# Host-packed weight rows of 8 or 16 KB in a two-layer hybrid trunk

### What is the reference?

```python
D_MODEL, SEQ, DEPTH, N_EXPERTS, D_EXPERT = 1024, 256, 2, 32, 256
for l in range(DEPTH):
    h = rmsnorm(x, norm_mix_g[l])
    proj = h @ w_in[l]                       # 1024 x 3232
    q_c, kv_c, k_r, u, gates = jnp.split(proj, COL_SPLITS, axis=-1)
    y_attn = mla_branch(q_c, kv_c, k_r, cos, sin, ..., w_uq[l], w_ukv[l], ..., w_attn_proj[l])
    y_ssm = s5_branch(u, ..., w_glu[l])
    g = jax.nn.sigmoid(gates).reshape(bsz, seq, N_BRANCH, D_MODEL)
    x = x + (g[:, :, 0, :] * y_attn + g[:, :, 1, :] * y_ssm) @ w_out[l]
    h = rmsnorm(x, norm_ffn_g[l])
    x = x + hier_moe(h, ...)                 # below
# hier_moe, t = h as (256, 1024), combine nonzero for 2 experts of a token:
for e in range(N_EXPERTS):
    hidden = jax.nn.silu(t @ w_exp_gate[e]) * (t @ w_exp_up[e])
    out = out + (hidden @ w_exp_down[e]).astype(jnp.float32) * combine[:, e:e + 1]
```

### What does the change do?

The host lays the large weights out anew: the rows that a partition receives in one load stand side by side in memory. Five arrays (w_mixing, w_narrow, w_keys, w_gate_up, w_down) replace the nine weight arrays. The loads keep their order, buffers, sizes, semaphores and waits, with these exceptions: the load of w_in's 160 narrow columns and of w_uq is now one array cut into two equal halves, where it was one load for each of the two; and gate and up come from one array. In a load of the mixing weights a partition's piece was 4 or 2 rows of 2 or 4 KB (8 rows of 640 bytes for the narrow columns), and is one of 8 KB (7 KB for the narrow ones; 8 KB and two of 4 KB for the very first block). In a load of gate, up or down a partition's piece was 4 rows of 4 KB (2 rows in a half load of down), and is one of 16 KB (8 KB in a half load). The layout inside the on-chip buffers is the same. No compute engine's instructions are touched. The loop that is skipped unless an expert has over 32 tokens is changed in the same way and not shown.

```diff
-        w_in = t["w_in"].rearrange("l (c p) n -> l p c n", c=KC)
-        w_uq = t["w_uq"].rearrange("l (p c) n -> l p c n", c=QC)
-        w_ukv = t["w_ukv"].rearrange("l (p c) n -> l p c n", c=KVC)
-        w_ap = t["w_attn_proj"].rearrange("l (c p) n -> l p c n", p=P)
-        w_glu = t["w_glu"].rearrange("l (c p) n -> l p c n", p=P)
-        w_out = t["w_out"].rearrange("l (c p) n -> l p c n", c=KC)
-        w_gate = t["w_exp_gate"].rearrange("l (q e) (p c) n -> (l q) p e (c n)", e=QUAD, c=KC)
-        w_up = t["w_exp_up"].rearrange("l (q e) (p c) n -> (l q) p e (c n)", e=QUAD, c=KC)
-        w_down = t["w_exp_down"].rearrange("l (q e) (p c) n -> (l q) p e (c n)", e=QUAD, c=2)
+        mixing, narrow, w_ukv = t["w_mixing"], t["w_narrow"], t["w_keys"]
+        w_gate_up, w_down = t["w_gate_up"], t["w_down"]
...
-                def load_a(a, dst0, src0, dst1, src1):
+                def load_a(a, dst=None, src=None):
...
-                    sp.dma_start(dst0, src0).then_inc(loaded_a[s], 16)
-                    sp.dma_start(dst1, src1).then_inc(loaded_a[s], 16)
-
-                def load_a_cols(a, w, c0):
-                    v = slotA_kc(a)
-                    load_a(a, v[:, 0:KC // 2, :], w[:, 0:KC // 2, c0:c0 + 512],
-                           v[:, KC // 2:KC, :], w[:, KC // 2:KC, c0:c0 + 512])
+                    if src is None:
+                        dst, src = slotA(a), mixing[l, a - (a > A_TAIL)]
+                    n = dst.shape[-1] // 2
+                    for half in (slice(0, n), slice(n, 2 * n)):
+                        sp.dma_start(dst[:, half], src[:, half]).then_inc(loaded_a[s], 16)
...
-                load_a(A_TAIL, wtail, layer_at["in"][:, :, 512:U0], wuq, layer_at["uq"])
+                load_a(A_TAIL, tail_uq, narrow[l])
...
-                    for u, w in enumerate((w_gate, w_up)):
+                    for u in range(2):
...
-                        sp.dma_start(gate_up_unit(k)[:, :, u, :], w[lq, :, :, c:c + D]).then_inc(gate_up_loaded[k], 16)
+                        part = slice(u * A_SIZE, (u + 1) * A_SIZE)
+                        sp.dma_start(gate_up_rows(k)[:, part], w_gate_up[lq, c, :, part]).then_inc(gate_up_loaded[k], 16)
...
-                        sp.dma_start(ringB[:, 2 * k:2 * k + 2, :].rearrange("p s (e n) -> p (s e) n", e=2),
-                                     w_down[lq, :, :, c:c + D]).then_inc(down_loaded[k], 16)
+                        sp.dma_start(ringB[:, 2 * k:2 * k + 2, :].rearrange("p s n -> p (s n)"), w_down[lq, c]).then_inc(down_loaded[k], 16)
...
+    narrow = np.concatenate([in_chunks(w_in[:, :, 512:U0]), a["w_uq"].reshape(DEPTH, P, -1)], 2)
+    split = lambda w: w.reshape(DEPTH * NQUAD, QUAD, P, 2, D).transpose(0, 3, 2, 1, 4)
+    gate_up = np.stack([split(a["w_exp_gate"]), split(a["w_exp_up"])], 3)
...
+        "w_mixing": np.stack([in_chunks(w) for w in blocks], 1),
+        "w_narrow": narrow,
+        "w_keys": a["w_ukv"].reshape(DEPTH, P, -1),
+        "w_gate_up": gate_up.reshape(DEPTH * NQUAD, 2, P, -1),
+        "w_down": split(a["w_exp_down"]).reshape(DEPTH * NQUAD, 2, P, -1),
```

More of the change, by code:

```diff
@@ L433, in slotA_kc @@
             return slotA(a).rearrange("p (c n) -> p c n", c=KC)
+        tail_uq = slotA(A_TAIL)[:, 0:KC * (U0 - 512) + QC * HEADS * QKD]
         wtail = slotA(A_TAIL)[:, 0:KC * (U0 - 512)].rearrange("p (c n) -> p c n", c=KC)
@@ L446, in gate_up_unit, with gate_up_rows @@
             return flat.rearrange("p (u e n) -> p e u n", e=QUAD, u=2)
+        def gate_up_rows(k):
+            if k == 0:
+                return first_gate_up
+            return ringA[:, 2 * k - 2:2 * k, :].rearrange("p s n -> p (s n)")
         def down_unit(k, e):
@@ L504, in _ @@
             for l in range(DEPTH):
-                layer_at = {k: layer_of(v, l) for k, v in (("in", w_in), ("uq", w_uq), ("ukv", w_ukv),
-                                                           ("ap", w_ap), ("glu", w_glu), ("out", w_out))}
-                def load_a(a, dst0, src0, dst1, src1):
+                def load_a(a, dst=None, src=None):
                     s = a % A_SLOTS
@@ L514, in load_a @@
                         sp.wait_ge(gate_up_free[1 + s // 2], l * A_USES[1 + s // 2])
-                    sp.dma_start(dst0, src0).then_inc(loaded_a[s], 16)
-                    sp.dma_start(dst1, src1).then_inc(loaded_a[s], 16)
-                def load_a_cols(a, w, c0):
-                    v = slotA_kc(a)
-                    load_a(a, v[:, 0:KC // 2, :], w[:, 0:KC // 2, c0:c0 + 512],
-                           v[:, KC // 2:KC, :], w[:, KC // 2:KC, c0:c0 + 512])
+                    if src is None:
[3 more added lines that the diff above has]
+                        sp.dma_start(dst[:, half], src[:, half]).then_inc(loaded_a[s], 16)
                 if l:
-                    load_a_cols(A_U, layer_at["in"], U0)
+                    load_a(A_U)
                 else:
-                    v = slotA_kc(A_U)
-                    sp.dma_start(v[:, 0:4, :], layer_at["in"][:, 0:4, U0:U0 + 512]).then_inc(first_u_loaded, 16)
-                    load_a(A_U, v[:, 4:6, :], layer_at["in"][:, 4:6, U0:U0 + 512], v[:, 6:8, :], layer_at["in"][:, 6:8, U0:U0 + 512])
+                    u_rows = mixing[l, A_U]
+                    sp.dma_start(slotA(A_U)[:, 0:4 * 512], u_rows[:, 0:4 * 512]).then_inc(first_u_loaded, 16)
+                    load_a(A_U, slotA(A_U)[:, 4 * 512:], u_rows[:, 4 * 512:])
                     for tt in range(TT):
@@ L532, in _ @@
                 load_c(l)
-                load_a_cols(A_Q, layer_at["in"], 0)
-                load_a(A_TAIL, wtail, layer_at["in"][:, :, 512:U0], wuq, layer_at["uq"])
+                load_a(A_Q)
+                load_a(A_TAIL, tail_uq, narrow[l])
                 if l:
                     sp.wait_ge(down_free[0], l * B_USES[0])
-                sp.dma_start(wukv, layer_at["ukv"]).then_inc(wukv_loaded, 16)
-                load_a_cols(A_G, layer_at["in"], G0)
+                sp.dma_start(ringB[:, 0, :], w_ukv[l]).then_inc(wukv_loaded, 16)
+                load_a(A_G)
                 if l == 0:
@@ L543, in load_gate_up @@
                 def load_gate_up(n):
-                    k, lq, c = n % UNITS_A, l * NQUAD + n // 2, n % 2 * D
+                    k, lq, c = n % UNITS_A, l * NQUAD + n // 2, n % 2
                     if n >= UNITS_A:
@@ L549, in load_gate_up @@
                         sp.wait_ge(o_psum, upto(l, o_psum, 4))
-                    for u, w in enumerate((w_gate, w_up)):
+                    for u in range(2):
                         if 0 < n < UNITS_A:
                             sp.wait_ge(free_a[2 * k - 2 + u], (l + 1) * A_FIRST)
-                        sp.dma_start(gate_up_unit(k)[:, :, u, :], w[lq, :, :, c:c + D]).then_inc(gate_up_loaded[k], 16)
+                        part = slice(u * A_SIZE, (u + 1) * A_SIZE)
+                        sp.dma_start(gate_up_rows(k)[:, part], w_gate_up[lq, c, :, part]).then_inc(gate_up_loaded[k], 16)
                 def load_down(n):
-                    k, lq, c = n % UNITS_B, l * NQUAD + n // 2, n % 2 * D
+                    k, lq, c = n % UNITS_B, l * NQUAD + n // 2, n % 2
                     if n >= UNITS_B:
@@ L571, in load_down @@
                     if k < 2:
-                        sp.dma_start(ringB[:, 2 * k:2 * k + 2, :].rearrange("p s (e n) -> p (s e) n", e=2),
-                                     w_down[lq, :, :, c:c + D]).then_inc(down_loaded[k], 16)
+                        sp.dma_start(ringB[:, 2 * k:2 * k + 2, :].rearrange("p s n -> p (s n)"), w_down[lq, c]).then_inc(down_loaded[k], 16)
                     elif k == 2:
-                        sp.dma_start(fourth_down.rearrange("p (e n) -> p e n", e=QUAD),
-                                     w_down[lq, :, :, c:c + D]).then_inc(down_loaded[k], 16)
+                        sp.dma_start(fourth_down, w_down[lq, c]).then_inc(down_loaded[k], 16)
                     else:
@@ L586, in load_down_half @@
                     dst = (last_down, fifth_down)[n % UNITS_B - 3][i]
[L587 to L601, removed]
+                    sp.dma_start(dst[:, 0:2 * D], w_down[l * NQUAD + n // 2, n % 2, :, 2 * i * D:2 * (i + 1) * D]).then_inc(down_loaded[n % UNITS_B], 16)
+                for a in (A_G + 1, A_G + 2, A_G + 3, A_GLU, A_GLU + 1, A_AP):
+                    load_a(a)
                 load_down(0)
                 load_down(1)
-                load_a_cols(A_OUT, layer_at["out"], 0)
+                load_a(A_OUT)
                 load_gate_up(0)
-                load_a_cols(A_OUT + 1, layer_at["out"], 512)
+                load_a(A_OUT + 1)
                 sp.wait_ge(y_used, upto(l, y_used, STILES))
@@ L629, in reload @@
                     lq = sp.snap(quad + l * NQUAD)
-                    gate, up, dn = (w[bass.ds(lq, 1)].rearrange("a p e n -> (a p) e n") for w in (w_gate, w_up, w_down))
+                    gate_up, dn = (w[bass.ds(lq, 1)].rearrange("a c p n -> (a c) p n") for w in (w_gate_up, w_down))
```

(20 more changed lines are left out.)

### Where does the old version spend its time?

The page is one execution under the profiler, slowest core; times in us unless marked ns, Lnnn a source line. Parts: engine busy times, 40 slices in busy tenths (PEclk is TensorE's granted clock), DMA queues, the critical chain, the costliest instruction groups (busy, mean ns, idle before and its releaser), DMA issues.

```text
span 930.0 us, 10224 instructions
## 1 busy us (share of the span) xinstructions
PE 780.7 (84%) x4040; PEld 390.2 (42%) x4040; DVE 405.9 (44%) x927; ACT 178.5 (19%) x441; POOL 37.4 (4%) x96
## 2 busy tenths in 40 slices
PE   5995989999989975687689989799998997687576
PEld 4652445444454431233256444454446452333132
DVE  5969997713252110110069799792306120111011
ACT  3221434420111100010031232443002110110001
POOL 4000000400100000000020000000001000000000
PEclk9997999999999988988999999999999998988899
DMA  9720422089679999999993242014994999999995
GB/s 341 289 90 1 181 90 91 1 316 404 245 272 411 409 409 408 409 409 409 408 395 137 91 173 97 20 72 160 399 389 168 373 408 409 410 409 409 409 408 215
DMA packets 76435, 259.10 MB, mean 279 GB/s; under 512 B 3424, under 2 KB 5600, under 8 KB 75872
## 3 DMA queue, kind: packets, MB, share of 16 engines
q1 hardware_dynamic: 75952, 258.33, 71.4%
q10 hardware_dynamic: 432, 0.07, 0.0%
HBM read 257.34 MB, written 1.05 MB: 278 GB/s over the span
## 4 chain that ended last, share of the span: by engine, by line
PE 44%; SPq 23%; DVE 16%; DMA 12%; issue 3%; ACT 2%; DVEq 0%; ACTq 0%
PE psum L1599 16%; SPq L553 11%; SPq L587 6%; PE psum L1943 6%; DMA arena<-in_w_exp_up 6%; DMA ringB<-in_w_exp_down 5%; PE psum L2008 5%; PE psum L1830 3%; SPq L575 3%; SPq L572 3%; PE psum L1997 3%; DVE arena L1266 2%; PE psum L1651 2%; PE psum L2023 2%; DVE arena L1285 1%
## 5 line engine op out<-in xcount | busy, mean ns | idle before, releaser
L1599 PE MATMUL psum<-ringA,hT 128*128 128x512 f32 (+1 forms) x384 | 149.6, 546 | 0.8 <-issue 0.8
L2008 PE MATMUL psum<-ringA,arena 128*32 128x512 f32 x640 | 88.2, 703 | 48.2 <-DMA ringA<-in_w_exp_up 46.8
L1599 PEld LDWEIGHTS psum<-ringA,hT 128*128 128x128 f32 x384 | 68.6, 190 | 75.9 <-issue 75.9
L1513 DVE SCALAR_TENSOR_TENSOR arena<-arena,psum 128x256 f32<-128x256 f32 x16 | 6.7, 421 | 213.4 <-ACT arena L988 213.4
L1599 PE MATMUL psum<-ringA,arena 128*128 128x512 f32 (+1 forms) x176 | 74.6, 581 | 2.0 <-ACT arena L814 1.1
L2008 PE MATMUL psum<-arena 128*32 128x512 f32 x384 | 49.1, 656 | 26.7 <-DMA arena<-in_w_exp_up 24.2
L2008 PEld LDWEIGHTS psum<-ringA,arena 128*32 128x32 f32 x640 | 24.9, 126 | 110.4 <-issue 110.4
L1997 PEld LDWEIGHTS psum<-arena 128*128 128x128 f32 x512 | 61.3, 200 | 19.9 <-issue 19.9
L1997 PE MATMUL psum<-arena 128*128 128x128 f32 x512 | 63.9, 285 | 6.6 <-issue 4.0
L1943 PE MATMUL psum<-ringA,hT 128*128 128x512 f32 x128 | 56.8, 596 | 1.6 <-ACT hT L965 1.2
L1599 PEld LDWEIGHTS psum<-ringA,arena 128*128 128x128 f32 x176 | 34.0, 196 | 40.3 <-issue 34.1
(11 more groups left out here) (252 smaller groups left out, 933.7 us busy)
## 6 DMA issues: line engine op xcount, KB each, us to landing
ringA<-in_w_exp_gate SPq DMA_DIRECT2D x20, 2048.0 KB, 20.1
ringA<-in_w_exp_up SPq DMA_DIRECT2D x20, 2048.0 KB, 23.6
ringB<-in_w_exp_down SPq DMA_DIRECT2D x14, 2048.0 KB, 22.2
arena<-in_w_exp_gate SPq DMA_DIRECT2D x12, 2048.0 KB, 22.8
arena<-in_w_exp_up SPq DMA_DIRECT2D x12, 2048.0 KB, 24.1
ringA<-in_w_in SPq DMA_DIRECT2D x23, 1024.0 KB, 7.9
arena<-in_w_exp_down SPq DMA_DIRECT2D x6, 2048.0 KB, 24.1
ringA<-in_w_glu SPq DMA_DIRECT2D x8, 1024.0 KB, 8.9
```

Source lines behind the costliest of these rows:

```text
L1599: last = mm(dst, lhs(c), rhs(c), start=c == 0, stop=c == n - 1, **kw)
L2008: last = mm(psum[e * SLOT:(e + 1) * SLOT, par, :], gathered[:, c0 + c, e * SLOT:(e + 1) * SLOT], unit[:, e, :, c, :], start=c0 + c == 0, s ...
```

### How fast was the old version?

| | before |
|---|---|
| time, median of 3 runs | 929.09 us (928.07 to 932.4) |
| the profiled execution: its own time | 931.82 us |
| the profiled execution: its span | 930.0 us |
| mean granted TensorE clock | 0.956 |
| TensorE busy | 780.7 us (84%) |
| VectorE busy | 405.9 us (44%) |
| ScalarE busy | 178.5 us (19%) |
| moved by DMA | 259.10 MB in 76435 packets |
| mean rate | 279 GB/s |
| packets under 2 KB / under 8 KB | 5600 / 75872 |

### What was expected?

The prediction took the expert stages to be bound by their weight stream at 409 GB/s; 6 us less per layer, 12 us in all, and under 1 us at the start gave 916.5 us, 909 to 924 in 8 cases of 10.

### Did it help?

The edit saved 1.5% of the run time.

| | before | after |
|---|---|---|
| time, median of 4 runs each | 930.54 us | 917.32 us (913.41 to 917.65) |
| ratio, with its 95% interval | | 0.985 (0.9811 to 0.9888) |
| span of the profiled execution | 930.0 us | 915.4 us |
| DMA packets | 76435 | 25619 |
| TensorE's waits for expert weights | 84.9 us | 66.3 us |

Lines of the page after, which answer to the earlier trace rows; a slice is now 22.9 us. The same 259.10 MB move, in a third of the packets.

A forecast was written before the change was run, and what follows sets the result against it.

The forecast's parts named there:

- The expert stage is bound by its weight stream: Expert stage of each layer: DMA engines full at 409 GB/s, TensorE waiting 85 us in all for expert weights.
- 422 GB/s, 6 us less in each layer, 12 us in all: Expert loads: rate rises from 409 to 422 GB/s, so 194 and 195 us become 188 and 189 us.
- a cost of about 8 ns per row: DMA engines: each row costs about 8 ns beside its bytes, giving 420 GB/s for 8 KB and 425 for 16 KB.
- The short windows in which 8 and 9 KB rows were thought to pass: Loads of w_uq and w_ukv at 24 to 28 and 480 to 486 us: 406 to 422 GB/s, about 414 mean.
- Between 35 us and 265 us faster loads buy nothing: From 35 to 265 us the chain runs through TensorE and VectorE, so faster loads gain nothing.
- The start gains under 1 us: Kernel start: under 1 us gained, as x lands behind 2 MB of w_in whose rows grow.
- The other side: Expert loads: 16 KB rows run at 385 GB/s, each layer loses 12 us, time 953 us; chance of slower 0.04.

### Why the prediction came out right, and where it was off

**The main cause, shown.** With the DMA engines full, every row costs one of the 16 engines a fixed time, about 9 ns, beside the time for its bytes, and both expert stages are bound by these loads. Rows of 16 KB instead of 4 KB raise the rate from 409 to 427 GB/s, and each layer's expert stage is 8.3 and 8.5 us shorter. Whether the fixed time is spent in the DMA engine, in memory or in what hands it the rows was not separated.

| expert rows | rate at 300 to 440 us | time |
|---|---|---|
| 2 KB | 387 GB/s | 956.2 us |
| 4 KB (weights repacked, same length as before) | 409 GB/s | 929.9 us |
| 8 KB | 421 GB/s | 920.1 us |
| 16 KB, 8 KB for an eighth of the bytes (the change) | 427 GB/s | 917.3 us |

As time per row on one of 16 engines, 4 KB is 4096 x 16 / 409 = 160.2 ns and 8 KB is 311.3 ns: 9.1 ns per row and 27.1 bytes per ns. As the rates are rounded to whole GB/s, the 9.1 can be 8.4 to 9.9. That line gives 387 GB/s for 2 KB and 427 for 16 KB. The first was worked out before it was measured, and came out at 387 in the first layer and 385 in the second; the second answers to the 427 that the change had already shown. Without the fixed part the line tends to 16 x 27.1 = 434 GB/s, so by this estimate rows beyond 16 KB have under 2% of rate left to win. The Trainium skill, DMA: Bandwidth & Descriptors, section Where 436 GB/s comes from, puts the ceiling of the 16 engines' ports at 435 GB/s; the limit of the line agrees. The same page, section Why small descriptors are slow (HBM only), speaks of about 3 cycles per packet and 32 bytes of descriptor data; at the 850 MHz of the page's fabric the first is an estimate of 3.5 ns, and the second, at 27.1 bytes per ns, of 1.2 ns. The runs show 9.1 ns in all, so these two would be about half of it.

**"The expert stage is bound by its weight stream": right.** The stream ran full at 409 GB/s before and at 427 after. TensorE's waits for weights fell from 84.9 to 66.3 us, by 18.6 us, and the expert stages became shorter by 16.8 us (8.3 and 8.5 us). With only the expert weights packed the kernel took 912.1 us against 932.0 us: the whole gain.

**"422 GB/s, 6 us less in each layer, 12 us in all": right in kind, too small.** This is the term that was off. The forecast read a cost of about 8 ns per row from the trace before, which gave 420 GB/s for 8 KB and 425 for 16 KB, and then took 422, for a load mix of two thirds or more at 16 KB. The rows of 8 KB are only in 6 of 16 down units of a layer, an eighth of the bytes, so its own two figures give 424. The rest lies in the line itself: a fixed time of about 8 ns was read where the long stretches give 9.1. The rate came out at 427. By that rate 194 us at 409 GB/s become 185.8 us, 8.2 us less in a layer, and the traces show 8.3 and 8.5. The short windows in which 8 and 9 KB rows were thought to pass, 414 GB/s in the mean, read too low: with expert rows of 8 KB the stage ran at 421.

**"Between 35 us and 265 us faster loads buy nothing": right for the loads; the time of the mixing stages still moved.** With only the mixing weights packed the kernel took 933.2 us against 932.0 us, ratio 1.0021. What the forecast had no term for is a few us of loss there. In the profiled execution of the changed kernel TensorE's granted clock stood at 0.50, 1.2 GHz, from 28 to 32 us, where the kernel before had 0.63; the first mixing stage ended 1.4 us later. The second layer's mixing stage took 178.3 us instead of 176.7, as the 32 matmuls of the scan's output took 3.51 us instead of 1.93, at a granted clock of 0.66 over the 5 us around them instead of 1.00. So of 16.8 us won in the expert stages, 2.9 us were lost again and 0.7 us came on at the end of the kernel: 14.6 us of span. Between the medians it is 13.2 us, as the profiled execution of the kernel before was itself 1.3 us slower than its median. That the forecast of 916.5 us lies so near the measured 917.3 us is luck in part: a gain that was sized too small and a loss that was not foreseen nearly cancel.

**"The start gains under 1 us": right.** The first step of ScalarE in the chain, which follows the landing of x, began at 14.72 us instead of 14.89.

**The other side, 16 KB rows worse than 4 KB rows at 385 GB/s: did not happen,** not even with the rows of a load 1 MB and 512 KB apart, which ran at 427 GB/s and took 915.0 us.

**Left open.** With only the expert weights packed the kernel is 5 us faster than with everything packed (912.1 us, 911.4 to 915.8, against 917.3 us, 913.4 to 917.7). In the profiled executions 4.6 us of it lie in the mixing stages. In the first of them the clock decides: the 16 matmuls of the u projection take 3.65 us at full clock, and 5.73 in the changed kernel. That packing the mixing weights is the cause is not shown. The kernel before does not pack them, loads the same up to that point as the kernel with only the expert weights packed, and still had a clock of 0.63 there and 5.34 us. In the second mixing stage three of the six kernels with packed mixing weights had 178.3 us and three had 176.7. And executions of one program lie as far apart: the changed kernel took 917.2, 917.4, 917.7 and once 913.4 us, the one with only the expert weights packed 911.4, 911.9, 912.2 and once 915.8 us, and the intervals of their ratios overlap (0.9811 to 0.9888, and 0.9771 to 0.984). What tips the clock in one execution and not in another stays open.

The rival that the issuer, once freed from a full queue, brought the gain was not run by itself. The queue's share of the chain falls along with the number of rows: 36% with 2 KB rows, 23% with 4 KB, 9% with 8 KB, 1% with 16 KB. Against the rival stand the trace before, in which the DMA engines were already full through the stage (share 1.03), and the rates: all four lie on one line of a cost per row, while the queue's share goes from 36% to 1%, and the rate alone gives 8.2 us of the 8.3 and 8.5 that each layer won.

### What carries over to other kernels?

Where a stretch runs with its DMA engines full, take the rate for each row length that the same trace holds, turn each into time per row on one engine, and draw the line: its value at a length of zero, the fixed time of a row, prices a longer row before anything is built. Trust long full stretches over windows of 2 us. From 2 to 4 KB it was worth 6% of rate here, from 4 to 8 KB 3%, from 8 to 16 KB 1.4%, and nothing at all in the stages that compute holds. When a queue's share of the chain vanishes, ask whether the engines behind it were ever idle before calling that the gain.

### What did the runs show of the hardware?

The cost per row of about 9 ns held from 2 KB to 16 KB without a bend: the line from two sizes hit the others to the GB/s in the first layer, and within 2 GB/s for 2 KB rows in the second. Two further things are worth knowing.

Rows of 16 KB at a pitch of 1 MB, and 16 and 8 KB at 512 KB, loaded at 427 GB/s, the same as rows side by side. The Trainium skill, DMA: Bandwidth & Descriptors, section Latency and other measured facts, has DMA copies between memory tensors, in rows of 16 KiB, fall with the pitch: 207 GB/s per direction at 512 KiB and 164 at 2 MiB, where 214 is full. At 512 KiB that is a loss of 3%. The loads into on-chip memory here, at 512 KB and 1 MB, show none.

With expert rows of 16 KB the issuing engine can run ahead of the data. Queue entries show it (start us, us; x2 is two loads). The first fence is the changed kernel, the second the one with 4 KB rows.

```profile
330.66 0.80 SPq L541 DMA_DIRECT2D arena<-in_w_gate_up  x2
...
332.45 0.43 SPq L573 DMA_DIRECT2D arena<-in_w_down  x1
332.93 5.39 SPq L573 DMA_DIRECT2D x<-in_w_down  x1
338.36 8.52 SPq L541 DMA_DIRECT2D ringA<-in_w_gate_up  x2
```

```profile
335.86 9.88 SPq L546 DMA_DIRECT2D arena<-in_w_gate_up  x2
345.80 4.90 SPq L579 DMA_DIRECT2D ssm_w<-in_w_down  x1
```

The same two gate and up loads, 4 MB, are handed over in 0.80 us with 16 KB rows and hold the issuer for 9.88 us with 4 KB rows, about as long as 4 MB take at 409 GB/s (10.3 us). It is not so for every load: with 16 KB rows the next ones hold the issuer too, for 5.39 and 8.52 us, and with 4 KB rows one load of 1 MB, at 353 us, was handed over in 0.47 us. With 8 KB rows short and long entries are mixed. How much the queue takes was not measured.
